# Two pieces of elementwise work rearranged between GpSimd and VectorE in a hybrid decoder step on 8 cores

## What was changed

Two edits, both of where and when an elementwise operation is done; what is computed stays the same.

1. GpSimd's scaling of the two states waits for `gated`, the gate product of VectorE, where it waited for `mix_ready`, an earlier product of VectorE.
2. GpSimd subtracts only the first six of the eight pairs of cache pages. The last two pairs (pages 12 to 15) are subtracted on VectorE, right behind `low(4)` and ahead of the maximum of the second half of the scores. TensorE waits for them on a semaphore of their own.

```diff
-            pool.wait_ge(sem("mix_ready"), 1)
+            pool.wait_ge(sem("gated"), 1)
             for b, h_ in enumerate((hp, h0)):
...
             pool.wait_ge(sem("lo_dve"), 1)
-            for q in range(NPG // 2):
+            for q in range(NPG // 2 - 2):
                 pool.wait_ge(sem("att_high"), 5 + q)
                 pool.wait_ge(sem("ct_mm"), q + 2)
...
             probabilities_low(1)
             low(4)
+            for q in (6, 7):
+                dve.wait_ge(sem("att_high"), 5 + q)
+                dve.wait_ge(sem("ct_mm"), q + 2)
+                dve.tensor_tensor(ckvL[:, 2 * q:2 * q + 2, :], ckv[:, 2 * q:2 * q + 2, :], ckvH[q][:].bitcast(f32),
+                                  ALU.subtract).then_inc(sem("last_pages_split"), 1)
 
             dve.wait_ge(sem("s_mm"), 8)
...
                 if t % 2 == 0:
-                    pe.wait_ge(sem("ckv_split"), t // 2 + 1)
+                    if t < 12:
+                        pe.wait_ge(sem("ckv_split"), t // 2 + 1)
+                    else:
+                        pe.wait_ge(sem("last_pages_split"), t // 2 - 5)
```

## The program it belongs to

```python
# decode attention, per sequence: 2048 cached tokens in 16 pages of 128, 8 heads, 8 new tokens
s = einsum('bqhr,bkr->bhqk', q_abs, c_kv) + einsum('bqhd,bkd->bhqk', q_pe, k_pe)
p = softmax(where(mask, s * scale, -inf))
o_lat = einsum('bhqk,bkr->bqhr', p, c_kv)          # c_kv: cached latent, 256 wide

# mixer: state carried over a chunk, output, skip and gate
h_final = chunk_decay * h + chunk_state            # (8 heads x 64, 128)
y = y + d_skip[:, None] * xs
g = y * silu(z)                                    # the gate product
g = g * rsqrt(mean(g * g) + eps) * ssm_norm
```

## Where the time went without the edit

| | us |
|---|---|
| median of 3 runs | 262.2 (261.79 to 263.27) |
| profiled execution, its own time | 262.94 |
| its spans, cores 0 to 7 | 259.0, 257.7, 259.6, 260.7, 258.5, 258.4, 260.2, 259.8 |
| core 3: TensorE busy with products | 248.7 (95%) |
| VectorE, ScalarE, GpSimd busy | 208.5, 166.4, 37.6 |
| chain that ended last | TensorE 84%, VectorE 12% |

### Its profile

How to read it: one execution, slowest core, us unless ns; L and a number is a source line. 1 busy time by engine, 2 the same in 40 slices (tenths; PEclk the granted TensorE clock), 3 DMA queues, 4 the chain that set the end, 5 groups by cost and what they waited for, 6 DMA issues and landing times.

```text
span 260.7 us, 4044 instructions; the slowest of 8 cores (257.7 to 260.7 us)
## 1 busy us (share of the span) xinstructions
PE 248.7 (95%) x1550; PEld 193.2 (74%) x1550; DVE 208.5 (80%) x309; ACT 166.4 (64%) x252; POOL 37.6 (14%) x61
## 2 busy tenths in 40 slices
PE   7999999999999999989997999999999999999990
PEld 3499999899999989858986776666666666666660
DVE  0496779999998494775977776999999999988833
ACT  2595395914442536847873647869888889777603
POOL 3004013110100126040299000000000000000000
PEclk9999999999999999995999799999999999999996
DMA  4969993952300099999537012999999999996001
GB/s 108 294 233 353 302 316 157 300 146 70 106 0 3 3 285 305 338 328 351 211 117 285 3 38 74 339 300 321 328 349 354 332 344 347 343 334 241 0 0 45
DMA packets 10533, 56.74 MB, mean 218 GB/s; under 512 B 2122, under 2 KB 2122, under 8 KB 5074
## 3 DMA queue, kind: packets, MB, share of 16 engines
q1 hardware_dynamic: 9142, 52.72, 60.7%
q0 software_dynamic: 224, 2.36, 2.9%
q10 hardware_dynamic: 1148, 1.41, 1.7%
HBM read 55.55 MB, written 0.93 MB: 217 GB/s over the span
## 4 chain that ended last, share of the span: by engine, by line
PE 84%; DVE 12%; issue 2%; ACT 1%; POOL 0%; DVEq 0%; ACTq 0%; POOLq 0%
PE pair L1357 12%; PE pair L1358 12%; PE pair L1361 12%; PE pair L1274 11%; PE pair L1412 4%; PE pair L1336 3%; PE pair L1385 2%; PE pair L1646 2%; PE pair L1624 2%; PE pair L1542 1%; DVE wlo L827 1%; DVE rk L943 1%; DVE cacc L905 1%; PE pair L1374 1%; PE pair L1286 1%
## 5 line engine op out<-in xcount | busy, mean ns | idle before, releaser
L1103 DVE TENSOR_TENSOR low<-slot,uhi 128x1024 fp32r<-128x1024 f32 x71 | 87.2, 1253 | 3.9 <-ACT uhi L512 3.6
L512 ACT ACTIVATE uhi<-slot 128x1024 fp32r<-128x1024 f32 x72 | 74.8, 1055 | 10.8 <-PE pair L1361 10.0
L1274 PE MATMUL pair<-xh,whi 128*128 128x260 f32 x128 | 37.3, 291 | 0.0
L1274 PE MATMUL pair<-xh,wlo 128*128 128x260 f32 x128 | 36.2, 282 | 0.0
L1274 PE MATMUL pair<-xl,whi 128*128 128x260 f32 x128 | 36.1, 282 | 0.0
L1357 PE MATMUL pair<-uhi,xg2H 128*72 128x512 f32 x64 | 25.9, 405 | 0.0
L1358 PE MATMUL pair<-low,xg2H 128*72 128x512 f32 x64 | 25.3, 395 | 0.0
L1361 PE MATMUL pair<-uhi,xg2L 128*72 128x512 f32 x64 | 25.2, 393 | 0.0
L1357 PE MATMUL pair<-uhi,hidH 128*72 128x512 f32 x62 | 24.6, 396 | 0.0
L1361 PE MATMUL pair<-uhi,hidL 128*72 128x512 f32 x62 | 24.4, 393 | 0.0
L1358 PE MATMUL pair<-low,hidH 128*72 128x512 f32 x62 | 24.3, 393 | 0.0
(11 more groups left out here) (352 smaller groups left out, 517.3 us busy)
## 6 DMA issues: line engine op xcount, KB each, us to landing
slot<-in_str SPq DMA_DIRECT2D x40, 1024.0 KB, 12.0
wraw<-in_win SPq DMA_DIRECT2D x8, 512.0 KB, 8.2
xw<-in_x SPq DMA_DIRECT2D x4, 520.0 KB, 9.7
wuq<-in_wuq SPq DMA_DIRECT2D x1, 1152.0 KB, 14.9
con<-in_con SPq DMA_DIRECT2D x1, 524.0 KB
wuk<-in_wuk SPq DMA_DIRECT2D x1, 512.0 KB, 11.2
wuv<-in_wuv SPq DMA_DIRECT2D x1, 512.0 KB, 5.4
slot<-in_str SPq DMA_DIRECT2D x1, 512.0 KB, 13.0
```

Source lines behind the costliest of these rows:

```text
L512: act.activation(uhi[high_buffer(j)][:], slots[s][:, b, :, :].rearrange("p k n -> p (k n)"), ACT.Copy).then_inc(sem("hi_ready"), 1)
L1103: dve.tensor_tensor(lows[s][:, b, :], slots[s][:, b, :, :].rearrange("p k n -> p (k n)"), uhi[high_buffer(j)][:].bitcast(f32), ALU.subtrac ...
L1274: m = pe.matmul(pair[u][:, h, 0:HALF], a[g % 3][:, k, :], b[:, k, h * HALF:(h + 1) * HALF], start=k == 0 and q == 0, stop=k == KT - 1 and ...
```

## Timing with the edit

Run time went down by 0.94%.

The changed kernel takes 260.03 us, the median of 9 runs (259.19 to 261.41). The kernel before, run beside it, takes 262.63 us (9 runs, 261.79 to 263.63). The ratio is 0.9906, with a 95% interval of 0.9878 to 0.9933: 2.6 us by the medians, 0.9% faster. The forecast was a gain of 1.35 us and a time of 260.8 us. The time lies inside the range, but the gain is nearly twice the one worked out, so a step is off. That the time comes nearer than the gain is luck: it was counted from a median of 262.2 us for the kernel before, and nine runs give 262.63.

A forecast was written before the change was run, and what follows sets the result against it. After 100 us, TensorE's own queue was taken to bound the kernel, except for waits at L1549 and L1690 and the clock round them. Terms -1.7 + 0.35 = -1.35 us off the median 262.2 gave 260.8 us, range 258.8 to 262.3.

The forecast's parts named there:

- A: TensorE's 1.1 us wait at L1549 for a probability block that ScalarE scales; one of two sizeable waits after 100 us.
- B: TensorE's 1.9 us wait at L1690 for VectorE's small diagonal `dgm`; moving page subtractions there was forecast to cost 0.35 us.
- A, the products and the start of L1549: The four L1077 products lose 1.59 us (2.50 to 0.91); L1549 starts 1.12 us sooner, when L1593 ends.
- A, the added wait of GpSimd: Later state scalings hold VectorE's state additions at no cost; bounds 0 and 2 x 0.67 us of delay to VectorE alone.
- A, the clock: The low-clock stretch round L1549 on core 3 shortens from 6.8 to 3.4 us but does not vanish.
- part A: State scaling waits for the gate product: 1.7 us gained on core 3, bounds 1.1 and 3.2.
- The second rival: Low clock of A goes altogether on the core that ends last: -2.85 us, 259.3 us; chance 0.18.
- B, who goes first: At 139.20 GpSimd's weight subtraction precedes VectorE's first page subtraction; TensorE waits 2.1 us before L1687; 0.35 us lost.
- The first rival: VectorE keeps the turn after `low(4)`, so page subtractions run first: together -4.2 us, 258.0 us; chance 0.12.
- B, the clock: Clock falls behind the moved wait too; three latent products cost 0.6 us that comes back, otherwise the loss is 0.9.
- the fourth rival: Stop ahead of the maximum makes TensorE wait 2.1 us and the next stretch low too: +1.5, 263.7 us; chance 0.08.

The follow-up runs named there:

- the earlier turn: TensorE turns the second maximum one latent group earlier, against all page pairs on GpSimd, state scaling behind gate product, weight subtraction behind `dgm`; 256.98 us, ratio 0.9778.
- edit 2 alone: Last two page pairs subtracted on VectorE, state scaling as before, against the kernel before; 262.98 us, ratio 1.0020.

## Looking back

### Why the prediction was right or wrong, point by point

- **Where the time is decided.** Right: only A and B count. But for the 0.5 us of length won by the earlier turn, the gain of each kernel here is in the two waits and the stretches at 1.2 GHz round them.
- **A, the products and the start of L1549.** Right: 0.91 us, and the start as L1593 ends, 1.12 us of wait gone. Without the clock the gain is 1.5 us, as read off core 0.
- **A, the added wait of GpSimd.** Right at zero: the state additions wait 0.78 and 0.25 us, the second ends 4.3 us behind the start of L1077 where it ended 4.7 us behind it before, and TensorE waits for neither.
- **A, the clock.** This is the step that failed: "The clock fell at 116.6, only 0.14 us into the wait, so removing the wait does not keep the slow stretch away". The -1.7 us of part A rests on it. In the changed kernel 7 of 8 cores have no low stretch in A, and where the wait was put back 8 of 8 have one. The second half of the sentence's thought held: where it still fell it lasted 3.4 us instead of 6.8. The inference was from one number on one core, that the fall came early in the wait; it does not show that the wait isn't needed for it, and a kernel without the wait had not been seen. The 0.14 us is the edge of the stretch that was asked for; the low level starts 0.30 us into the wait, and on the other cores of the kernel before that had it, 0.2 to 2.0 us behind the wait's start. The second rival, "The low clock of A goes altogether", with -2.85 us, is nearest to the -2.6 us measured. What the runs put in the step's place: L1549 following at once keeps the clock up on most cores, L1549 put off by 0.9 us or more does not, idle or not. The gain of A is -1.5 without the clock and about -1.1 from fewer and shorter low stretches on the last core.
- **B, who goes first.** Right, by the row that was named: the weight subtraction, issued first, went first, and VectorE's next instruction stood 2.886 us. The first rival falls with it. The wait moved from L1690 to the maximum with its length kept (2.02 us) and cost 0.4 us by lengths, 0.35 by the times of edit 2 alone.
- **B, the clock.** Half right: it still falls behind the moved wait, on 4 of 8 cores of the changed kernel against 6 before. That three latent products at half speed cost nothing in the end was right too: with 3.4 us behind B edit 2 adds 0.4 us, not 0.9. On core 6 the stretch is 6.8 us, as in the fourth rival, and costs 2.5 us: the longest path of all, 145.0 us, and that core ends half a microsecond before core 7 only because it came to A 1.4 us sooner.
- **The last core.** The prediction followed core 3 alone. The end is set by whichever core has the worst pair of stretches plus the latest arrival at A, a spread of 1.6 us in the changed kernel (112.5 to 114.1). In the kernel before four of eight cores had the worst pair, so one of them was near certain to end last; in the profile of the changed one no core had it.

The Trainium skill (SBUF — State Buffer, Who interferes with whom) calls the port pair of VectorE and GpSimd an exclusive lock, held for a whole instruction, with the order of issue deciding who blocks. The changed kernel agrees with 2.886 us for a subtraction of 0.677 us, and the kernel with the weight subtraction behind `dgm` shows that the order can be set by one wait.

**What stays open**: whether it is the delay of L1549 or the work put in its place that brings the low clock when TensorE has no wait; why edit 1 still has a fall on 5 of 48 cores; and why a wait of 1.1 us brings it in A and one of 1.2 us does not behind B.

### What to carry to other kernels

When an engine's instruction takes several times its usual length, look at what the other engine of the pair began just before it, and put the work that nobody waits for (here one weight subtraction) behind the path's small instructions with a wait, before moving work from one engine to the other: the move was worth +0.4 us, the wait -3.1 (-2.6 on top of the move). Count a wait of TensorE of 1 us or more with what its clock may do after it, 0.6 to 2.5 us here beside the wait itself, and don't conclude from where a fall begins on one core that the wait has no part in it. Filling the wait with added products gave 0.4 us here, taking it away 2.6. And one profile is one execution: count a thing that differs from core to core over all of them. With several cores, take for each its span less its start at the place of the change, and group by low stretches; it separates terms of 0.4 us that the medians hardly show.

### What the runs showed of the hardware that I had not expected

- The same wait brings the low clock on most but not all cores: 21 of 24 for 1.1 to 1.2 us in A, behind the L1593 products, and 40 of 56 for 1.8 to 2.0 us behind B, but none of 8 for a wait of 1.2 us behind B. Work of 0.9 us in place of the wait in A does not keep the clock up.
- A stretch of 6.8 us in A began while TensorE waited, twelve times of twelve, and costs 1.6 to 1.8 us (both kernels with the wait and 3.4 us behind B). One of 3.4 us costs 1.5 or 1.6 us where it starts with the L1549 products and 0.6 us where it starts 2.2 us behind the L1593 products. Behind B 3.4 us cost 1.2 us and 6.8 us twice that.
- Even the smallest instruction with SBUF operands can stand behind GpSimd: the 8x64 subtraction 0.93 or 1.22 us instead of 0.20, the 64x64 product 2.10 us instead of 0.25.
